# Inverse square roots of the norms: logarithm and exponential on ACT in place of an inversion on DVE and a square root on ACT

## The diff under test

The inverse root's first value is exp(-0.5 ln v), two operations on ACT, where it was the square root (ACT) of the inversion (DVE). The refinement on DVE stays. ACT reads v itself, so it now waits for the operation of DVE that writes v: for the tokens' norms by the semaphore that counted that operation already, for the heads' by root_ask, which moves there. The set named at the start is another one.

```diff
...
@@ -269,7 +269,7 @@
         sq_ready = sem("sq_ready")
         sq_added = sem("sq_added")
         ssq_read = sem("ssq_read")
-        root_ask, root_done = sem("root_ask"), sem("root_done")
+        root_ask, log_done, root_done = sem("root_ask"), sem("log_done"), sem("root_done")
         rx_ready = sem("rx_ready")
         diag_ready = sem("diag_ready")
         rstd_ready = sem("rstd_ready")
@@ -1245,16 +1245,21 @@
 
         @block.scalar
         def _(act):
-            roots = [0]
+            roots = [0, 0]
 
             def gain(name, k):
                 return par[:, PC[name] + k:PC[name] + k + 1]
 
-            def root(rows=P, cols=TB):
-
-                roots[0] += 1
-                act.wait_ge(root_ask, roots[0])
-                act.activation(v4[0:rows, 1, 0:cols], v4[0:rows, 1, 0:cols], ACT.Sqrt).then_inc(root_done, 1)
+            def root(rows=P, cols=TB, at=0, asked=None):
+
+                if asked is None:
+                    roots[0] += 1
+                act.wait_ge(*(asked or (root_ask, roots[0])))
+                r = v4[0:rows, 1, at:at + cols]
+                roots[1] += 1
+                act.activation(r, v4[0:rows, 0, at:at + cols], ACT.Ln).then_inc(log_done, 1)
+                act.wait_ge(log_done, roots[1])
+                act.activation(r, r, ACT.Exp, scale=-0.5).then_inc(root_done, 1)
 
             def high_and_square(q, k, ready):
 
@@ -1273,7 +1278,7 @@
                     act.wait_ge(units_done, u - RING + 1)
                 act.activation(wh[:, u % RING, :], raw[:, u % RING, :], ACT.Copy).then_inc(high_done, 1)
 
-            act.preload_act_table_set("exp_and_others")
+            act.preload_act_table_set("natural_log_exp_and_others")
             act.wait_ge(in_par, 16)
             for u in range(3):
                 split_high(u)
@@ -1281,7 +1286,7 @@
                 high_and_square(0, k, (in_x[k // 2], 16))
             split_high(3)
             split_high(4)
-            root()
+            root(asked=(ssq_read, 1))
             split_high(5)
             split_high(6)
             take_rstd(0, B[7])
@@ -1355,7 +1360,7 @@
                 act.activation(ar(A_P, KD, S)[:, m, :], x[:, m, :], ACT.Square).then_inc(sq_ready, 1)
             for m in range(KD):
                 act.activation(xh[:, m, :], x[:, m, :], ACT.Copy, scale=gain("g_b", m)).then_inc(xh_ready, 1)
-            root()
+            root(asked=(ssq_read, 2))
             kraw = ar(A_KT, TB, P)
             sqk = ar(A_KT + 512, TB, P)
             act.wait_ge(rx_ready, 2)
@@ -1412,7 +1417,7 @@
 
             for m in range(KD):
                 high_and_square(2, m, (x_new, KD + m + 1))
-            root()
+            root(asked=(ssq_read, 3))
             r0, r1, r2 = ar(A_R0, TB, 384), ar(A_R1, TB, 384), ar(A_R2, TB, 384)
             sqg = ar(A_SQG, TB, 384)
             act.wait_ge(rx_ready, 3)
@@ -1463,7 +1468,7 @@
 
             for m in range(KD):
                 high_and_square(3, m, (x_new, 2 * KD + m + 1))
-            root()
+            root(asked=(ssq_read, 4))
 
 
             up = ar(A_P + 4096, 2, 512)
@@ -1499,10 +1504,9 @@
             def gain(name, k):
                 return par[:, PC[name] + k:PC[name] + k + 1]
 
-            def rsqrt(rows, cols, y):
-
-                v, r, t = (v4[0:rows, i, 0:cols] for i in range(3))
-                dve.reciprocal(r, v).then_inc(root_ask, 1)
+            def rsqrt(rows, cols, y, at=0):
+
+                v, r, t = (v4[0:rows, i, at:at + cols] for i in range(3))
                 asks[0] += 1
                 dve.wait_ge(root_done, asks[0])
                 link(dve.tensor_tensor(t, v, r, ALU.mult))
@@ -1683,7 +1687,7 @@
                 v = head_view(0, n)
                 link(dve.tensor_tensor(rx2[:], rx[:], rx[:], ALU.mult))
                 link(dve.tensor_tensor(v, v, rx2[:].unsqueeze(2).to_broadcast([P, TB, n]), ALU.mult))
-                link(dve.tensor_scalar(v4[:, 0, 0:TB * n], v4[:, 0, 0:TB * n], 1.0 / HD, EPS, ALU.mult, ALU.add))
+                dve.tensor_scalar(v4[:, 0, 0:TB * n], v4[:, 0, 0:TB * n], 1.0 / HD, EPS, ALU.mult, ALU.add).then_inc(root_ask, 1)
                 link(rsqrt(P, TB * n, v4[:, 1, 0:TB * n]))
                 link(dve.tensor_tensor(head_view(2, n), head_view(1, n), rx[:].unsqueeze(2).to_broadcast([P, TB, n]),
                                        ALU.mult))
@@ -1836,7 +1840,7 @@
                     .then_inc(evac_d, 1)
 
             dve.wait_ge(evac_a, FREE[("kc", 0)][1])
-            link(dve.tensor_scalar(v4[0:31, 0, 0:1], skc[0:31, :], 1.0 / HD, EPS, ALU.mult, ALU.add))
+            dve.tensor_scalar(v4[0:31, 0, 0:1], skc[0:31, :], 1.0 / HD, EPS, ALU.mult, ALU.add).then_inc(root_ask, 1)
             link(rsqrt(31, 1, v4[0:31, 1, 0:1]))
             dve.tensor_scalar(kcd[0:31, :].rearrange("p (c d) -> p c d", c=2),
                               kcr[0:31, :].unsqueeze(1).to_broadcast([31, 2, HD]),
```

## The program it belongs to

```python
def rmsnorm(x, g):
    x32 = x.astype(jnp.float32)
    y = x32 * lax.rsqrt(jnp.mean(x32 * x32, axis=-1, keepdims=True) + EPS)
    return (y * g.astype(jnp.float32)).astype(x.dtype)
...
        x = rglru_layer(...)                        # norm 1 (tokens)
        kv = rmsnorm(x, kv_norm_g) @ w_kv           # norm 2 (tokens)
        k = rmsnorm(kv[:, :, 0], k_norm_g)          # norm of the keys' heads
        x = swa_layer(x, k, v, ...)                 # tokens as norm 2, norms of the queries' heads
...
    # second block: norm 3 (tokens), norms of the heads in nsa_mixer and dilated_mixer,
    # of the compressed keys, then norm 4 (tokens) before the MLP
```

## Baseline

| what | value |
|---|---|
| median of 3 runs | 1278.28 us (1277.13 to 1289.42) |
| the profiled execution: own time, span | 1274.64 us, 1272.7 us |
| busy PE / PEld / DVE / ACT / POOL | 1171.0 / 983.2 / 687.6 / 417.6 / 561.3 us |
| mean granted clock of TensorE | 0.941 of full speed |
| chain that ended last | PE 64%, DVE 16%, issue 10%, ACT 8%, POOL 2% |

### One profiled run, no edit

One profiled execution on the slowest core, in us unless ns is written; L12 is line 12 of the kernel. 1 busy time (PEld: TensorE's weight loads), 2 busy tenths in 40 slices (PEclk: granted clock), 3 DMA queues, 4 the chain that ended last, 5 costly groups with the idle time before them and its releaser, 6 DMA issues.

```text
span 1272.7 us, 16172 instructions
## 1 busy us (share of the span) xinstructions
PE 1171.0 (92%) x5805; PEld 983.2 (77%) x5805; DVE 687.6 (54%) x1114; ACT 417.6 (33%) x841; POOL 561.3 (44%) x444
## 2 busy tenths in 40 slices
PE   6999986998979889999598998999799999999998
PEld 5877874886869887888487887688588888888887
DVE  5767766658366763615946666653853152251341
ACT  5375675122145550213243554432221020020110
POOL 0000006856642223968514004100956676666663
PEclk9999997998989999999799599967999999999999
DMA  6222232222320100323202002000323223232231
GB/s 243 100 83 99 83 99 78 91 73 90 99 67 18 34 18 24 115 96 120 76 32 85 1 1 67 18 17 1 102 97 99 99 85 98 98 99 95 90 111 49
DMA packets 27276, 97.14 MB, mean 76 GB/s; under 512 B 3024, under 2 KB 3408, under 8 KB 27088
## 3 DMA queue, kind: packets, MB, share of 16 engines
q1 hardware_dynamic: 27216, 96.32, 22.6%
HBM read 94.21 MB, written 2.10 MB: 76 GB/s over the span
## 4 chain that ended last, share of the span: by engine, by line
PE 64%; DVE 16%; issue 10%; ACT 8%; POOL 2%; DMA 0%; DVEq 0%; SPq 0%; POOLq 0%; ACTq 0%
PE bank L1210 28%; PE bank L900 9%; PE bank L902 8%; PE bank L901 8%; PE bank L598 3%; PE bank L629 3%; PE bank L613 2%; DVE arena L1596 2%; DVE arena L1634 1%; DVE wl L1546 1%; ACT wh L1274 1%; POOL wl L424 1%; DVE xl L1516 1%; ACT arena L1307 1%; DVE arena L1635 1%
## 5 line engine op out<-in xcount | busy, mean ns | idle before, releaser
L424 POOL TENSOR_TENSOR wl<-raw,wh 128x1024 fp32r<-128x1024 f32 x141 | 344.4, 2442 | 11.8
L421 POOL TENSOR_TENSOR hold<-hold 128x2 f32<-128x2 f32 x141 | 50.2, 356 | 629.9 <-PE bank L902 340.6
L422 POOL TENSOR_SCALAR wh<-raw 128x1024 fp32r<-128x1024 f32 x141 | 158.9, 1127 | 0.2 <-issue 0.2
L900 PE MATMUL bank<-xh,wh 128*128 128x512 f32 x312 | 131.1, 420 | 24.8 <-DVE xl L1516 13.6
L902 PE MATMUL bank<-xh,wl 128*128 128x512 f32 x312 | 125.8, 403 | 0.0
L901 PE MATMUL bank<-xl,wh 128*128 128x512 f32 x312 | 125.7, 403 | 0.0
L900 PE MATMUL bank<-yh,wh 128*128 128x512 f32 x264 | 106.5, 403 | 18.3 <-ACT arena L1307 12.1
L901 PE MATMUL bank<-yl,wh 128*128 128x512 f32 x264 | 105.3, 399 | 0.0
L902 PE MATMUL bank<-yh,wl 128*128 128x512 f32 x264 | 105.0, 398 | 0.0
L1479 ACT ACTIVATE arena<-arena 128x512 f32<-128x512 f32 x32 | 20.2, 633 | 251.5 <-DVE arena L1874 251.5
L629 PE MATMUL bank<-arena 128*128 128x64 f32 (+1 forms) x612 | 94.2, 290 | 3.9 <-DVE arena L738 2.4
(11 more groups left out here) (230 smaller groups left out, 2444.1 us busy)
## 6 DMA issues: line engine op xcount, KB each, us to landing
raw<-weight_units SPq DMA_DIRECT2D x173, 512.0 KB, 3.4
x<-x_in SPq DMA_DIRECT2D x4, 512.0 KB, 7.9
out_fm<-x SPq DMA_DIRECT2D x8, 256.0 KB, 2.1
arena<-tables SPq DMA_DIRECT2D x1, 1024.0 KB, 11.1
par<-params SPq DMA_DIRECT2D x1, 166.0 KB, 2.2
arena<-swa_table SPq DMA_DIRECT2D x1, 128.0 KB, 11.0
ident<-identity SPq DMA_DIRECT2D x1, 64.0 KB, 8.7
```

The costliest lines, as they stand in the source:

```text
L421: pool.tensor_tensor(hold[:], hold[:], hold[:], ALU.add).then_inc(held, 1)
L422: pool.tensor_scalar(wh[:, j, :], raw[:, j, :], 1.0, 1.0, ALU.mult, ALU.mult).then_inc(high_done, 1)
L424: pool.tensor_tensor(wl[:, j, :], raw[:, j, :], wh[:, j, :], ALU.subtract).then_inc(split_done, 1)
L900: pe.matmul(out, lh, rh, start=start, stop=False)
```

## Measured

Faster: a run takes 0.65% less time than it did.

| | kernel before | after the change |
|---|---|---|
| median of 42 executions each | 1277.43 us | 1278.18 us |
| lowest to highest | 1265.36 to 1290.40 us | 1258.34 to 1280.60 us |
| the profiled execution: own time, span | 1274.64, 1272.7 us | 1267.97, 1266.0 us |
| mean granted clock in it | 0.941 | 0.945 |

The ratio of after to before is 0.9935, 95% interval 0.991 to 0.996: about 8 us less. It compares, for each kernel, only the executions within 1.5% of that kernel's fastest, and as the changed kernel had a few at 1257 to 1259 us (two of the 42, and one beside them), this keeps 10 of its 42 executions, nine of them at 1258 to 1268 us, but 34 of the 42 of the kernel before, 30 of them at 1274 to 1280 us. Over all 42 the medians differ by 0.75 us the other way, the means by 2.5 us this way.

The account below looks back on a forecast made before the run. The kernel was taken as TensorE-bound (92% busy), waiting at some roots for a serial DVE and ACT chain. Terms -1.3 + 1.2 + 0.9 + 0.5 = +1.3 us gave 1278.3 to 1279.5 us, range 1273 to 1285.

Parts of the forecast that it names:

- the four terms of that sum: Load gone at 37.97 us -1.3 us; query root +1.2; large root of the second block's heads +0.9; DVE beside POOL +0.5.
- seven roots load a set between Ln and Exp: Between first and last root, Ln gets a set without Exp; 7 x 1.28 = 9.0 us of ACT time, nothing hiding it.
- the load ahead of the Exp near 38 us: At the first root, the set named at the start serves both functions; the load on the chain goes, -1.3 us.
- the roots near 313 and 337 us: With the one near 301 us, roots that PE works through, so their added loads are not exposed.
- The rival by which one set serves both functions everywhere: At every root no load is added; saved load and inversions give about 1276 us; no separate chance given.
- the root near 366 us: Second query root, exposed: load +1.28 us, second ACT operation +0.25, DVE inversion -0.36; +1.2 us.
- the one near 602 us: Large root of the second block's heads, exposed: load +1.28 us, ACT +0.27, inversion -0.61; +0.9 us.
- near 550 us: DVE's next operation stands 2.21 us beside a POOL subtraction; a later start costs 0 to 1.3 us, say 0.5.
- the last of the sum: After the four terms make +1.3 us, only shifted DVE and POOL overlaps were allowed for, some us either way.
- moved collisions of DVE with POOL: DVE operations meeting POOL's at other times, said to give some us either way around 1279.5 us.

## Review

### Why the time came out so

**The main cause.** The prediction added up to 1.3 us more (1279.5 us, range 1273 to 1285 us); the ratio is 0.65%, about 8 us, less. What the faster executions of the changed kernel lead by is the length of a half-clock stretch of TensorE (1.2 instead of 2.4 GHz) in the second attention, not the roots. It starts near 698.6 us, behind some 7 us in which TensorE has little but transposes and small products; its length varies between executions. The kernel before had 37.5 us of it in its trace (1274.64 us), the changed kernel 17.1 us (1267.97 us) and, unedited, in another execution 58.0 us (1278.24 us). Up to 695 us the changed kernel is 0.7 us behind in the first of its traces, level in the second; the 8.4 us won by 736 us in the first turn into 0.04 us lost in the second. With 14 extra matmuls ahead of this stretch, so that the clock stays at 2.4 GHz there, the kernel takes 1271.10 us without the change and 1271.81 us with it. By its own path, then, the change does not win 8 us: it costs between nothing and 2 us (0.7 us between these medians, 1.97 us at 695 us in the two traces behind them, 0.69 us and -0.01 us in the two without extra matmuls). The medians of all 42 executions, 1277.43 and 1278.18 us, differ by as little. That this lies near the forecast +1.3 us is luck: the four terms of that sum, forecast as -1.3, +1.2, +0.9 and +0.5 us, measured about -1.2, +0.6, 0.0 and +0.1 us, and the rest up to 695 us is in two smaller terms of the clock, below, and in the first product, which already started 0.67 and 0.28 us later.

**What stays open.** Of 42 executions, 9 of the changed kernel and 4 of the kernel before took 1270 us or less; 8 of the kernel before and none of the changed one took 1284 us or more. Equal odds would give a split as uneven as 8 to none about once in 180 times, if executions are independent, so the change may well alter the mix of executions, by moving the work a microsecond or so; by what, was not settled. No trace shows an execution of 1284 us or more or one of 1257 to 1259 us; that their times too come from this stretch is not shown. Four more executions of the changed kernel lay at 1276 to 1278 us.

**Right: where loads come and go.** The prediction had seven roots load a set between Ln and Exp and the load ahead of the Exp near 38 us vanish. The trace has exactly these: seven loads of 1283 ns at Exp, seven in idle time at Ln, none at 38 us. It also had TensorE work through the roots near 313 and 337 us: from 310 to 366 us its distance between the kernels stays at -1.85 us. "ScalarE: Activation LUTs" of the Trainium skill, section "Table sets: the hidden batching unit", states that ln followed by exp takes one load because one set has both; here it takes two at seven of nine roots, 14 loads in all. The rival by which one set serves both functions everywhere (1276 us) failed with that.

**Right in mechanism, about right in size: the load that went near 38 us.** Forecast -1.3 us. At 76 us TensorE stands on average 1.0 us ahead in the five traces of changed kernels without this load, and 0.2 us behind in the three traces with it (the kernel before, the same with extra matmuls, and the changed kernel with the load put back): -1.2 us.

**Mis-sized: the loads on the path.** Forecast +1.2 us for the root near 366 us, +0.9 us for the one near 602 us, +0.5 us near 550 us. Measured between the products on both sides in the traces of the changed kernel: +0.6 us, 0.0 us (-0.12 to -0.01) and 0.0 to +0.2 us. For the root near 602 us the other four traces of changed kernels show -0.27 to +0.05 us; the one among them without the load at Exp shows -0.06 us, no less than those with it. With the load taken away at the root near 366 us alone, TensorE loses 0.10 us instead of 0.88 us from 302 to 379 us. What the prediction missed is that most of DVE's chain behind these roots waits beside POOL's subtractions, and a later start only changes which operation waits. Near 366 us, before, the four multiplications from 369.10 us took 4.64 us beside a subtraction of POOL; after, the subtraction falls on an operation of the refinement (2.20 us instead of 0.18 us), and the four take 2.50 us. DVE near 603 us before, with one of POOL's subtractions (start us, us, instruction):

```profile
603.59 0.23 DVE L1508 TENSOR_TENSOR v<-v 128x72 f32<-128x72 f32 x1 [0.33 <-ACT v L1257]
603.82 2.36 POOL L424 TENSOR_TENSOR wl<-raw,wh 128x1024 fp32r<-128x1024 f32 x1
603.86 2.41 DVE L1509 TENSOR_TENSOR v<-v 128x72 f32<-128x72 f32 x1
606.30 1.10 DVE L1510 TENSOR_SCALAR v<-v 128x72 f32<-128x72 f32 x1
607.44 2.48 DVE L1511 TENSOR_TENSOR v<-v 128x72 f32<-128x72 f32 x1
...
611.09 4.37 DVE L1805 TENSOR_TENSOR arena<-arena,v 128x256 f32<-128x256 f32 x3
```

and after:

```profile
605.37 1.75 DVE L1512 TENSOR_TENSOR v<-v 128x72 f32<-128x72 f32 x1 [1.91 <-ACT v L1262]
607.15 1.12 DVE L1513 TENSOR_TENSOR v<-v 128x72 f32<-128x72 f32 x1
608.27 2.39 POOL L424 TENSOR_TENSOR wl<-raw,wh 128x1024 fp32r<-128x1024 f32 x1
608.30 2.42 DVE L1514 TENSOR_SCALAR v<-v 128x72 f32<-128x72 f32 x1
610.76 0.23 DVE L1515 TENSOR_TENSOR v<-v 128x72 f32<-128x72 f32 x1
...
612.01 4.37 DVE L1809 TENSOR_TENSOR arena<-arena,v 128x256 f32<-128x256 f32 x3
```

The first operation behind the root starts 1.78 us later after the change, the sixth (611.09 and 612.01 us) 0.92 us, and 0.8 us of that was there before the root (the reduction ahead started at 597.80 us before, 598.59 us after). The same near 550 us, where a later start was priced at 0 to 1.3 us; ACT, POOL and DVE after the change:

```profile
550.33 1.28 ACT L1262 ACT_TABLE_LOAD   x1
550.39 2.37 POOL L424 TENSOR_TENSOR wl<-raw,wh 128x1024 fp32r<-128x1024 f32 x1
551.62 0.21 ACT L1262 ACTIVATE v<-v 128x4 f32<-128x4 f32 x1
551.93 0.85 DVE L1512 TENSOR_TENSOR v<-v 128x4 f32<-128x4 f32 x1 [1.86 <-ACT v L1262]
```

DVE's operation took 2.21 us before; now it starts later and takes 0.85 us, and both times it ends with POOL's subtraction (552.21 and 552.18 us before, 552.78 and 552.76 us after).

**Missing: the clock.** The step of the prediction that failed is the last of the sum: beside the path it allowed only for "moved collisions of DVE with POOL", some us either way, with a lower bound of 1273 us, and put TensorE's clock at nothing without a reason. The clock's share was in the trace before (0.50 and 0.60 at 700 to 740 us, two thirds at 840 to 880 us). In its place the runs showed that the half clock from 698 us on moves one and the same kernel by 10 us between executions (17.1 us of it in 1267.97 us, 58.0 us in 1278.24 us), more than all terms of the sum together. Two smaller terms of the same kind were missing too. Without the load near 38 us TensorE wins 1.06 us from 290 to 302 us, where a second half-clock stretch of 3.4 us is gone (with the load put back it wins nothing). And the half clock that runs past the first scores of the first attention costs the changed kernel 1.3 us by 410 us (without the load of the root ahead of it still 1.6 us, so that load is not what sets it).

### What to carry to other kernels

Before pricing a change of a microsecond, look at how long TensorE stays at half clock and after which stretch of light work the clock fell; if a stretch of tens of microseconds hangs on such a place, a comparison is only as good as the mix of executions in it, and the start times of the same product in both traces tell the change's own share from the clock's. In this kernel a pair of functions cost two loads at seven roots although a set with both exists: name the set, and check what the next function behind it needs. A load that delays a chain which waits beside another engine's operations may cost nothing.

### What the runs showed of the hardware

At half clock TensorE was shown busy for 20.00 of 20 us and yet stayed there, in one stretch for 58.0 us; in another execution of the same program it rose after 17.1 us with the same work behind it. Fourteen matmuls of 512 columns, 3.4 us, put into the light stretch kept the clock at 2.4 GHz from 695 to 766 us; a stretch of 47.8 us opened 130 us later, as it also did in a trace of the changed kernel without them whose stretch at 698 us had lasted only 13.7 us.

Of two multiplications of DVE on the same 128x72 elements near 603 us, in the kernel before, one took 0.23 us where no subtraction of POOL ran, the other 2.41 us beside one of 2.36 us that began 0.04 us ahead of it.

"ScalarE: Activation LUTs" of the Trainium skill, section "What ACT_TABLE_LOAD costs", gives 1283 ns for the load, as measured here, and a drain of about 1380 ns beside it for every switch. No such drain shows here: Ln starts at 364.77 us, the load at 365.01 us, Exp at 366.31 us, 1.54 us after Ln's start in all.
